# A gated-convolution mixer and ConvFFN layer on eight cores: pairwise sums of the second norm's squares, other raw outputs, and a new order of the early calls

**Profiler page.** The page is one execution under the profiler, slowest core; times in us unless marked ns, Lnnn a source line. Parts: engine busy times, 40 slices in busy tenths (PEclk is TensorE's granted clock), DMA queues, the critical chain, the costliest instruction groups (busy, mean ns, idle before and its releaser), DMA issues.

```text
span 332.8 us, 7018 instructions; the slowest of 8 cores (317.2 to 332.8 us)
## 1 busy us (share of the span) xinstructions
PE 319.8 (96%) x2440; PEld 311.6 (94%) x2440; DVE 242.4 (73%) x401; ACT 166.3 (50%) x299; POOL 4.8 (1%) x10
## 2 busy tenths in 40 slices
PE   6877989999999999999999999999999999999996
PEld 3866978999999999999999999999999999999996
DVE  0788974799977968899789998679787974434520
ACT  1546544554345446656487666365556563333300
POOL 1200000000000000020000000000000000000000
PEclk9998688888888888888888999999999999999999
DMA  6999999999999999947549876677976477764100
GB/s 159 320 326 339 337 345 289 270 312 327 334 306 287 288 321 336 338 157 251 193 131 296 237 216 208 198 223 211 268 218 234 163 227 218 236 201 121 31 33 17
DMA packets 22645, 79.20 MB, mean 238 GB/s; under 512 B 2513, under 2 KB 3665, under 8 KB 22610
## 3 DMA queue, kind: packets, MB, share of 16 engines
q1 hardware_dynamic: 22610, 78.75, 75.4%
HBM read 77.69 MB, written 1.05 MB: 237 GB/s over the span
## 4 chain that ended last, share of the span: by engine, by line
PE 86%; DMA 6%; SPq 3%; ACT 2%; issue 1%; DVE 1%; ACTq 0%; DVEq 0%
PE ps L861 26%; PE ps L864 26%; PE ps L865 26%; PE ps L873 8%; DMA raw<-weights 6%; SPq L362 2%; PE ps L887 1%; DVE ada L596 1%; ACT sq L446 1%; SPq L357 1%; ACT w_hi L417 0%; ACT h_hi L451 0%; ACT shift L439 0%; SPq L349 0%; PE ps L900 0%
## 5 line engine op out<-in xcount | busy, mean ns | idle before, releaser
L861 PE MATMUL ps<-h_hi,w_hi 128*128 128x260 f32 (+2 forms) x448 | 131.7, 294 | 6.2 <-DVE h_lo L632 6.2
L864 PE MATMUL ps<-h_lo,w_hi 128*128 128x260 f32 (+2 forms) x448 | 130.4, 291 | 0.0
L865 PE MATMUL ps<-h_hi,w_lo 128*128 128x260 f32 (+2 forms) x448 | 130.3, 291 | 0.0
L417 ACT ACTIVATE w_hi<-raw 128x1024 fp32r<-128x1024 f32 x92 | 96.5, 1053 | 43.1 <-PE ps L861 31.4
L655 DVE TENSOR_TENSOR w_lo<-raw,w_hi 128x1024 fp32r<-128x1024 f32 x92 | 111.0, 1217 | 3.4 <-ACT w_hi L417 3.1
L861 PEld LDWEIGHTS ps<-h_hi,w_hi 128*128 128x128 f32 x448 | 90.6, 202 | 7.2 <-issue 7.1
L864 PEld LDWEIGHTS ps<-h_lo,w_hi 128*128 128x128 f32 x448 | 90.6, 202 | 0.2
L865 PEld LDWEIGHTS ps<-h_hi,w_lo 128*128 128x128 f32 x448 | 90.6, 202 | 0.0
L861 PE MATMUL ps<-mid_hi,w_hi 128*128 128x256 f32 (+2 forms) x288 | 83.3, 289 | 0.0
L865 PE MATMUL ps<-mid_hi,w_lo 128*128 128x256 f32 (+2 forms) x288 | 82.5, 287 | 0.0
L864 PE MATMUL ps<-mid_lo,w_hi 128*128 128x256 f32 (+2 forms) x288 | 82.5, 287 | 0.0
(11 more groups left out here) (79 smaller groups left out, 215.0 us busy)
## 6 DMA issues: line engine op xcount, KB each, us to landing
raw<-weights SPq DMA_DIRECT2D x98, 512.0 KB, 6.0
ada<-ada_t SPq DMA_DIRECT2D x48, 512.0 KB, 13.4
x<-x_t SPq DMA_DIRECT2D x2, 520.0 KB, 6.3
out_t<-work SPq DMA_DIRECT2D x8, 128.0 KB, 4.2
cols_sb<-cols SPq DMA_DIRECT2D x1, 77.5 KB, 9.5
work<-c_row SPq DMA_DIRECT2D x1, 4.0 KB
```

The lines of the kernel that those rows point to most:

```text
L417: act.activation(w_hi[:, n % SPLIT, :], raw[:, n % RAW, :], ACT.Copy).then_inc(w_hi_made, 1)
L861: first = pe.matmul(out_cols, hi, v_hi, start=start, stop=False)
L864: pe.matmul(out_cols, hi, v_lo, start=False, stop=False)
L865: op = pe.matmul(out_cols, lo, v_hi, start=False, stop=stop)
```

**Timings so far.**

| | before |
|---|---|
| time, median of 3 | 334.94 us (334.54 to 335.21) |
| time of the profiled execution | 334.37 us |
| its span, slowest core (5) | 332.8 us |
| span of cores 0 to 3, granted clock | 317.2 to 317.8 us, 0.999 to 1.000 |
| span of cores 4 to 7, granted clock | 332.0 to 332.8 us, 0.907 to 0.910 |
| PE / DVE / ACT busy, core 5 | 319.8 / 242.4 / 166.3 us |
| bytes moved | 79.20 MB, mean 238 GB/s |

**Task.**

```python
D_MODEL = 1024; SEQ = 2048; D_FF = 2816; TAPS = 3
def rmsnorm(x, g):
    return x * rsqrt(mean(x * x, axis=-1) + 1e-6) * g
def short_conv_mixer(h, w_in, w_conv, w_out):
    b_gate, c_gate, xh = split(h @ w_in, 3)
    return (b_gate * causal_dwconv(c_gate * xh, w_conv)) @ w_out
def conv_ffn(h, w_up, w_conv, w_down):
    u, g = split(h @ w_up, 2)
    return (silu(causal_dwconv(u, w_conv)) * g) @ w_down

sh1, sc1, gt1, sh2, sc2, gt2 = split(silu(c) @ ada_w + ada_b, 6)
h = rmsnorm(x, ln_mix_g) * (1 + sc1) + sh1
x = x + gt1 * short_conv_mixer(h, ...)        # "x1" in the kernel
h = rmsnorm(x, ln_ffn_g) * (1 + sc2) + sh2
x = x + gt2 * conv_ffn(h, ...)
```

**Change tried.** The squares of the eight chunks of `x1` used to be summed over features by TensorE chunk by chunk (8 times 3 small products, placed among the mixer's output products and the first products of the up projection). Now VectorE adds the squares of chunks 0 to 7 in pairs of chunks first, and TensorE sums two slots once. The raw outputs 17, 20 and 22 become 15, 18 and 21. The spare products that TensorE makes before `rstd` and before the first chunk go from 14, 9 and 8 to 12, 13 and 12. The spread of the second `rstd` moves from unit 1, output 2, to unit 2, output 1, of the first up units. Loads, ScalarE's calls and VectorE's calls up to step 40 are written out one by one in another order; later steps keep the old loops.

```diff
-RAW_UNITS = (NK - 2, NK - 1, NK, 17, 20, 22)
+RAW_UNITS = (NK - 2, NK - 1, NK, 15, 18, 21)
...
+        def x1_squares(i):
+
+            return (sq[:, 0:2, 0:N2], more_h[:, :, 0:N2], h[:, 0:2, 0:N2], more_h[:, :, 0:N2])[i]
...
-            for k in range(NK):
-                load_ada(2 * k)
-                load_ada(2 * k + 1)
-                if k == 0:
-                    sp.dma_start(cols[:], cols_in).then_inc(const_loaded, 16)
-                load_weights(k)
...
+            load_ada(0)
+            load_ada(1)
+            sp.dma_start(cols[:], cols_in).then_inc(const_loaded, 16)
+            load_ada(2)
+            load_weights(0)
+            load_weights(1)
+            load_ada(3)
+            load_ada(4)
+            load_weights(2)
+            load_weights(3)
+            load_ada(5)
+            load_ada(6)
+            load_ada(7)
+            load_ada(8)
+            load_weights(4)
...
             def square(d):
                 act.wait_ge(x1_made, d + 1)
-                if d >= SQ_RING:
-                    act.wait_ge(summed, 1 + d - SQ_RING + 1)
-                act.activation(sq[:, d % SQ_RING, 0:N2], x[:, d, HALO:N1], ACT.Square).then_inc(squared, 1)
+                if d >= NK - 2:
+                    act.wait_ge(x1_added, 1)
+                act.activation(x1_squares(d // 2)[:, d % 2, :], x[:, d, HALO:N1], ACT.Square).then_inc(squared, 1)
...
+            make_shift(0, 0)
             split(0)
             act.wait_ge(bias_made, 2)
-            for k in range(NK):
-                make_scale(0, k)
-                if k > 0 and k not in RAW_UNITS:
-                    split(k)
-                make_shift(0, k)
-                if k == 0:
-                    copy_rstd(0)
-                make_first_h(k)
-                make_first_h_hi(k)
-            for s in range(TILES, LAST_STEP):
+            make_scale(0, 0)
+            split(1)
+            make_first_h(0)
+            make_first_h_hi(0)
+            split(2)
+            split(3)
+            copy_rstd(0)
+            make_scale(0, 1)
+            make_shift(0, 1)
+            make_first_h(1)
+            make_first_h_hi(1)
...
+            for s in range(40, LAST_STEP):
...
+            def add_x1_pair(i):
+
+                first = x1_squares(0)
+                dve.wait_ge(squared, 2 * i + 2)
+                if i > 1:
+                    dve.wait_ge(x1_added, i - 1)
+                dve.tensor_tensor(first, first, x1_squares(i), ALU.add).then_inc(x1_added, 1)
...
-            for k in range(NK):
-                add_up(2 * k)
-                add_up(2 * k + 1)
-                if k == 0:
-                    split(0)
-                    make_xr(0)
-                if k + 1 < NK:
-                    make_xr(k + 1)
-                if k > 0 and k not in RAW_UNITS:
-                    split(k)
-                if k not in RAW_UNITS:
-                    make_first_h_lo(k)
-            make_first_h_lo(NK - 2)
-            for s in range(TILES, LAST_STEP + 1):
+            add_up(0)
+            add_up(1)
+            add_up(2)
+            make_bias(1)
+            split(0)
+            make_xr(0)
+            add_up(3)
+            make_first_h_lo(0)
+            split(1)
+            add_up(4)
+            make_xr(1)
+            make_xr(2)
+            add_up(5)
+            make_xr(3)
+            make_first_h_lo(1)
+            add_up(6)
+            add_up(7)
+            split(2)
+            split(3)
+            make_first_h_lo(2)
+            make_xr(4)
+            make_xr(5)
+            add_up(8)
+            add_up(9)
+            make_xr(6)
+            make_first_h_lo(3)
+            add_up(10)
+            make_first_h_lo(4)
+            add_up(11)
+            split(4)
+            make_xr(7)
+            make_first_h_lo(5)
+            split(5)
...
-            def sum_chunk(d):
-                pe.wait_ge(squared, d + 1)
-                sum_squares(1, d % SQ_RING, d == 0, d == NK - 1)
+            def sum_x1_squares():
+                pe.wait_ge(x1_added, NK // 2 - 1)
+                groups, size = groups_of(1)
+                for slot in range(2):
+                    for g in range(groups):
+                        op = pe.matmul(ps[0:size, SUMS + g, 0:1], sq[:, slot, g * size:(g + 1) * size], ones[:, 0:1],
+                                       start=slot == 0, stop=slot == 1)
+                op.then_inc(summed, 1)
...
-            warm_up(14)
+            warm_up(12)
             pe.wait_ge(squares_added, NK // 2)
-            sum_squares(0, 0, True, True)
-            warm_up(9)
+            sum_squares()
+            warm_up(13)
             spread_rstd(0)
-            warm_up(8)
+            warm_up(12)
...
-                    if d == OPEN:
-                        for i in range(OPEN - 2):
-                            sum_chunk(i)
-                    sum_chunk(d - 2)
...
-                    if i == 0 and o == 0:
-                        sum_chunk(NK - 2)
-                    if i == 0 and o == 2:
-                        sum_chunk(NK - 1)
-                    if i == 1 and o == 2:
+                    if i == 1 and o == 0:
+                        sum_x1_squares()
+                    if i == 2 and o == 1:
                         spread_rstd(1)
```

More of the change, by code:

```diff
@@ L288, in build_program @@
         shift_made = sem("shift_made")
-        pair_squared, squared = sem("pair_squared"), sem("squared")
+        pair_squared, squared, x1_added = sem("pair_squared"), sem("squared"), sem("x1_added")
         summed, mean_made, rstd_made = sem("summed"), sem("mean_made"), sem("rstd_made")
@@ L362, in load_ada @@
                 sp.dma_start(ada[:, j % ADA, :], ada_in[j]).then_inc(ada_loaded[j % ADA], 16)
-            for k in range(NK):
-                load_ada(2 * k)
-                load_ada(2 * k + 1)
-                if k == 0:
-                    sp.dma_start(cols[:], cols_in).then_inc(const_loaded, 16)
-                load_weights(k)
-            j = 2 * NK
-            for n in range(NK, UNITS):
+            load_ada(0)
+            load_ada(1)
+            sp.dma_start(cols[:], cols_in).then_inc(const_loaded, 16)
@@ new lines, in _ @@
+            load_ada(2)
[10 more added lines that the diff above has]
+            load_weights(4)
+            load_ada(9)
+            load_ada(10)
+            load_ada(11)
+            load_weights(5)
+            load_weights(6)
+            load_ada(12)
+            load_ada(13)
@@ new lines, in _ @@
+            load_ada(14)
+            load_ada(15)
+            load_weights(7)
+            load_weights(8)
+            load_ada(16)
+            load_weights(9)
+            load_weights(10)
+            load_weights(11)
+            load_ada(17)
+            load_ada(18)
+            load_weights(12)
+            load_weights(13)
+            load_weights(14)
+            load_weights(15)
+            load_weights(16)
+            load_weights(17)
+            load_ada(19)
+            load_ada(20)
@@ new lines, in _ @@
+            load_weights(18)
+            load_weights(19)
+            load_ada(21)
+            load_ada(22)
+            load_ada(23)
+            load_ada(24)
+            load_weights(20)
+            load_ada(25)
+            load_weights(21)
+            load_weights(22)
+            load_weights(23)
+            load_weights(24)
+            load_weights(25)
+            load_ada(26)
+            load_ada(27)
+            load_weights(26)
+            load_weights(27)
+            load_ada(28)
@@ new lines, in _ @@
+            load_weights(28)
+            load_ada(29)
+            load_ada(30)
+            load_ada(31)
+            load_ada(32)
+            load_weights(29)
+            load_ada(33)
+            load_ada(34)
+            load_weights(30)
+            load_weights(31)
+            load_weights(32)
+            load_ada(35)
+            load_weights(33)
+            load_weights(34)
+            load_ada(36)
+            load_ada(37)
+            load_ada(38)
+            load_weights(35)
@@ L372, in _ @@
+            load_ada(39)
+            load_weights(36)
+            load_weights(37)
+            load_weights(38)
+            load_weights(39)
+            load_weights(40)
+            load_weights(41)
+            load_weights(42)
+            j = 40
+            for n in range(43, UNITS):
                 load_weights(n)
@@ L444, in make_first_h @@
                 act.wait_ge(xr_made, k + 1)
+                act.wait_ge(scale_made, k + 1)
                 act.wait_ge(shift_made, k + 1)
@@ L484, in make_v_hi @@
             def make_v_hi(d):
+                act.wait_ge(x1_made, d + 1)
                 act.wait_ge(scale_made, NK + d + 1)
@@ L533, in _ @@
-            for s in range(TILES, LAST_STEP):
+            make_scale(0, 0)
[9 more added lines that the diff above has]
+            make_first_h_hi(1)
+            make_shift(0, 2)
+            make_scale(0, 2)
+            make_first_h(2)
+            make_first_h_hi(2)
```

(293 more changed lines are left out.)

**Outcome.** Run time went down by 4.9%.

The changed kernel took 319.11 us (median of 4, 318.53 to 333.39) beside 334.93 us: a ratio of 0.9513, 95% interval 0.9491 to 0.9536. The prediction was 333.6 us, between 331.2 and 336.6. Its direction holds, its size does not: 15.8 us came, where 1.3 us were forecast.

What follows compares the result with a forecast made beforehand. The prediction took TensorE to bound the kernel and summed 334.94 - 3.3 (sums of squares) + 2.0 (longer phase 1) = 333.6 us, between 331.2 and 336.6 us.

Steps and rivals of the forecast that it cites:

- That TensorE bounds the kernel and waits only in phase 1: Whole kernel: TensorE busy 319.8 of 332.8 us, with 6.2 us in five phase 1 waits for the low half of h.
- The sums of squares: TensorE's chain: six blocks of 0.46 us go, saving 2.8 us, plus 0.5 us of delay behind them; together 3.3 us.
- Phase 1: Start of the kernel: its end comes 2.0 us later, through a later rstd copy, one more product and unit 0's later split.
- Unit 3's weights: Phase 1 loads: ordered three loads earlier, they should land at about 25 us instead of 30.76 us.
- VectorE stood: Phase 1, before chunk 1: VectorE would stand some 3 us, against the 1 to 2 us of gaps before.
- One reading: Phase 1: chunk 5's low half at 42.31 us ends the waiting; VectorE's reductions and splits ahead of chunk 5 stay unchanged.
- VectorE's pair additions: Three additions of squares on VectorE, claimed to fall in a stretch where it has gaps; no time was added for them.
- the first term of the sum, 334.94 us: The starting time in the sum, from which 3.3 us were taken and to which 2.0 us were added.
- The strongest way to another time: Phase 1: unit 3's weights still land near 30 us, rstd's copy delays chunks 1 to 5; 6 us longer, 337.6 us.

**Why the prediction priced the work about right and missed the time by 14 us.**

**The main cause.** The kernel before runs at 319 to 322 us when its cores keep full clock, and at 334 to 337 us (once 343 us) when at least one pair of cores is granted 0.81 of it for 159 us. In phase 1 its TensorE stops five times, mostly for 1.4 to 1.6 us, at full clock and restarts. In the traces pairs fell at such restarts; in four sessions 33 of 48, 25 of 44, 9 of 44 and 2 of 68 pairs fell. The changed kernel's phase 1 has two longer stops, the products of one tile between them, with the clock at half for 3 to 10 us around them, and from then on no stop in phase 1 over 1.1 us; of its pairs 2 of 40 fell. With the stops of the kernel before filled by spare products and nothing else changed it took 321.7 us instead of 335.9 us, and 2 of 24 pairs fell instead of 25 of 44. With the first stop left in and the other four filled 5 of 28 pairs fell, beside 9 of 44 in the kernel before. With three stops of up to 1.7 us put into the changed kernel, by idle VectorE operations, 5 of 24 pairs fell and it took 338.5 us.

**That TensorE bounds the kernel and waits only in phase 1** was right of the kernel before, and it is what misled: the forecast priced a wait at its own length, 6.2 us in all. These waits did not even get shorter (7.7 us for the low half of h and for rstd after). What changed was where they lay and what clock the cores had behind them.

**The sums of squares, forecast to give 3.3 us:** about right as the price of what was removed. At full clock each of the six blocks that went had held up TensorE by 0.5 us, 3.0 us in all. With this part of the change alone the cores that had lost clock spanned 330.3 us in the middle instead of 332.9 us, and the time fell by 0.64%, or 2.1 us. On cores at full clock the same part alone cost 3.9 us (322.0 us instead of 318.1 us), as TensorE then waited for VectorE.

**Phase 1, forecast to end 2.0 us later:** right, and mostly for the reason given. Unit 3's weights landed by 25.96 us (25 was forecast), VectorE stood for 4.0 us ahead of chunk 1 (3), and on core 0 the raw products began at 48.44 us instead of 46.44 us, 2.0 us later. By the first split product behind them (58.73 instead of 57.66 us) 1.1 us were left of that. One reading was off: the new order does change a split ahead of the end of the waiting, as VectorE's split of unit 5 now stands behind the low half of chunk 5, and TensorE's last stop (1.06 us) is for that split.

**VectorE's pair additions, forecast to fall into gaps:** wrong, by 1 us. Between 100 and 140 us VectorE was busy 33.0 of 40 us on the slowest core of the kernel before, which had lost clock, but 39.3 us on its core 0 at full clock: there were no gaps to speak of once TensorE ran at full clock. In the changed kernel TensorE stands there for 0.3 to 1.4 us (1.15 us on core 4), in waits for VectorE, where it was busy all the time before.

**The sum of these:** at full clock 1 us is gained. Full-clock cores of the two kernels in the same session span 317.1 and 318.1 us in the middle. The forecast of 1.3 us was about the right price of the work, with some luck: the missed wait for VectorE and what phase 1 gave back behind its raw products are about 1 us each and cancel.

**The step that failed** is the first term of the sum, 334.94 us: it took over the granted clock of the kernel before as if no change could touch it. That clock was worth 15 us, and the changed kernel kept it in three of its four executions. The page before showed that it was not a constant: in the same execution cores 0 to 3 had 1.000 and spanned 317.5 us, and cores 4 to 7 had 0.909 and spanned 332.5 us. The strongest way to another time should have been "the clock stays up, 319 us". It was missed on the side of the gain, and the range, 331 to 337 us, held only what one of the two clocks allows. What those rows could not tell is that this change would bring it about.

The Trainium skill, "TensorE: Matmul & The Clock Gate", section "Seeing it yourself", describes a peak-current limiter that takes a whole die to 13/16 of the clock once a third core on it starts dense matmuls, and holds it there while the load lasts. The level agrees with the traces here (0.812). The rest does not: single pairs of a die fell (cores 6 and 7 alone, with 4 and 5 at full clock), all eight cores ran 283 us of dense matmuls at full clock in the changed kernel, and the clock came back after 159 us with TensorE still busy all the time. By the page's rule all eight cores would have been at that level while the load lasted; the measurement decides.

**What stays open.** Not every restart takes a pair down, and sessions differ by much (2 of 68 against 33 of 48 pairs for one and the same kernel). The four sessions ran on four different chips, so chip and session cannot be told apart. That the changed kernel is quicker because it lacks the stops at full clock rests on both directions of the experiment, but the way back is weaker. With the three longer stops 5 of 24 pairs fell, in a session in which the kernel before fell in 2 of 68 and in which the changed kernel itself was not run. With stops of about 1.7, 1.3 and 1.0 us 2 of 28 fell, hardly more than without them (2 of 40). Length and full clock alone are not enough either: the changed kernel has a stop of 1.3 to 1.5 us at full clock before its first product on three cores of its trace (1.50 us on core 4), and no trace shows a fall there. Part of the protection may lie elsewhere in its phase 1. In the traces the two cores of a pair that fell had restarted within 0.5 us of each other, counted from the fall; whether that matters was not tested.

**What to carry to other kernels.**

Before a time is added up, look at the granted clock of every core: if cores that do the same work differ, their spans give the price of the clock (here 15 us) and the sum needs one branch for each level. In a kernel on all cores, short and regular stops of TensorE at full clock can cost far more than their length; a few products into unused PSUM columns that end just before the next data are there are a cheap trial. And compare two kernels in the same session: the same change is worth 4.9% where the kernel before loses clock, and about 0.3%, by the spans, where it does not.

**What the runs showed of the hardware that was not expected.**

- A pair of cores is the unit of the fall to 0.812. On all twelve cores that show it it lasts 159 us (24.25 to 183.77 us on core 4 of the kernel before, 44.9 to 203.7 us on core 2 of the kernel before with its copy of rstd moved back, in which TensorE stood for 8.3 to 9.5 us in phase 1), and it costs 15 us of span on this kernel.
- It began within 0.35 us of a restart of TensorE behind 1.38 to 1.60 us of standing in every trace that has one, and never in the nearly unbroken matmuls from 60 to 300 us on all eight cores.
- A fall to half clock, 3 to 10 us long, came, from phase 1 on, during or behind stops of 1.76 us and more (1.76 us at 35.4 us on core 7 of the kernel before with four of its five stops filled, 8.3 to 9.5 us with its copy of rstd moved back), but not each time: core 1 of the kernel before stood for 2.25 us at 34 us and kept full clock. What it costs by itself no run shows.
- 11 spare products of 240 columns behind each of five units cost nothing that could be seen: full-clock cores spanned 318.6 us in the middle with them and 318.5 us without, in the same session.
